# The scaling of a recurrent state moved from GpSimd to VectorE, with VectorE's and ScalarE's work reordered around it

**Trace summary.** The page is one execution under the profiler, slowest core; times in us unless marked ns, Lnnn a source line. Parts: engine busy times, 40 slices in busy tenths (PEclk is TensorE's granted clock), DMA queues, the critical chain, the costliest instruction groups (busy, mean ns, idle before and its releaser), DMA issues. The chain is left out here.

```text
span 2803.4 us, 39194 instructions
## 1 busy us (share of the span) xinstructions
PE 2593.6 (93%) x14872; PEld 2093.9 (75%) x14873; DVE 1854.6 (66%) x2484; ACT 1349.9 (48%) x2028; POOL 548.0 (20%) x501
## 2 busy tenths in 40 slices
PE   8999978888869599999998699889999899999998
PEld 7988846565658488888886688666687688888887
DVE  5542056676654699999997843677778888886314
ACT  5111056666631487777786432346644343343312
POOL 0000035556510110000000510220001334430000
PEclk9999979898989699999999899999999999999999
DMA  5456121111054599999996511010121222333314
GB/s 192 177 196 262 75 76 50 55 42 54 17 184 155 205 401 409 408 411 408 409 412 257 184 57 52 1 61 2 38 100 61 76 82 67 90 90 116 132 49 162
DMA packets 165715, 439.60 MB, mean 157 GB/s; under 512 B 21916, under 2 KB 102225, under 8 KB 152273
## 3 DMA queue, kind: packets, MB, share of 16 engines
q1 hardware_dynamic: 150976, 383.83, 37.3%
q0 software_dynamic: 8848, 33.03, 3.1%
q10 hardware_dynamic: 5760, 20.97, 1.8%
HBM read 358.63 MB, written 79.17 MB: 156 GB/s over the span
## 5 line engine op out<-in xcount | busy, mean ns | idle before, releaser
L135 PE MATMUL psum<-part,expert_x_high 128*128 128x512 f32 x520 | 207.5, 399 | 2.9 <-issue 1.5
L137 PE MATMUL psum<-part,expert_x_low 128*128 128x512 f32 x520 | 203.7, 392 | 0.0
L135 PE MATMUL psum<-project_w_high,high 128*128 128x448 f32 (+1 forms) x512 | 194.6, 380 | 3.5 <-DVE low L399 3.5
L136 PE MATMUL psum<-project_w_low,high 128*128 128x448 f32 (+1 forms) x512 | 193.6, 378 | 0.0
L137 PE MATMUL psum<-project_w_high,low 128*128 128x448 f32 (+1 forms) x512 | 193.5, 378 | 0.0
L130 DVE TENSOR_TENSOR expert_down_low<-expert_down,expert_down_high 128x2048 fp32r<-128x2048 f32 x62 | 139.3, 2288 | 39.6 <-ACT expert_down_high L125 39.6
L130 DVE TENSOR_TENSOR expert_gate_low<-expert_gate,part 128x2048 fp32r<-128x2048 f32 x64 | 143.9, 2288 | 9.9 <-ACT part L125 8.4
L135 PE MATMUL psum<-part,ffn_w_high 128*128 128x512 f32 x352 | 139.0, 395 | 10.7 <-DVE ffn_u L4448 6.3
L130 DVE TENSOR_TENSOR expert_up_low<-expert_up,part 128x2048 fp32r<-128x2048 f32 x64 | 143.8, 2288 | 1.0 <-ACT part L125 1.0
L136 PE MATMUL psum<-ffn_b_low,ffn_w_high 128*128 128x512 f32 x352 | 138.3, 393 | 0.0
L125 ACT ACTIVATE expert_down_high<-expert_down 128x2048 fp32r<-128x2048 f32 x62 | 115.4, 1909 | 19.4 <-ACT expert_y L2443 19.4
(11 more groups left out here) (755 smaller groups left out, 7344.0 us busy)
## 6 DMA issues: line engine op xcount, KB each, us to landing
expert_gate<-in_w_gate_dram SPq DMA_DIRECT2D x32, 2048.0 KB
expert_up<-in_w_up_dram SPq DMA_DIRECT2D x32, 2048.0 KB, 10.1
expert_down<-in_w_down_dram SPq DMA_DIRECT2D x32, 2048.0 KB, 10.8
ffn_w<-in_ffn_w_up_dram SPq DMA_DIRECT2D x44, 512.0 KB, 4.3
y_rows<-expert_y ACTq DMA_DIRECT2D x32, 512.0 KB, 10.9
hidden_rows<-ffn_hidden SPq DMA_DIRECT2D x20, 512.0 KB, 3.1
ffn_hidden<-hidden_rows SPq DMA_DIRECT2D x20, 512.0 KB, 3.8
down_w<-in_ffn_w_down_dram SPq DMA_DIRECT2D x39, 256.0 KB, 2.6
```

Of the source, the lines that this page charges most:

```text
L135: pe.matmul(out, left[0], right[0], start=start, stop=False)
L136: pe.matmul(out, left[0], right[1], start=False, stop=False)
L137: return pe.matmul(out, left[1], right[0], start=False, stop=stop)
```

**Starting point.**

| | before |
|---|---|
| median of three runs | 2805.45 us |
| profiled execution | 2805.14 us, span 2803.4 us |
| TensorE (PE) busy | 2593.6 us, 93% |
| VectorE (DVE) busy | 1854.6 us, 66% |
| ScalarE (ACT) busy | 1349.9 us, 48% |
| GpSimd (POOL) busy | 548.0 us, 20% |
| mean granted TensorE clock | 0.959 |

**Computes.**

```python
def rwkv7_time_mix(feats, mu, w0, w_up, a0, a_up, g_up, k_k, k_a, r_k, gn_gain):
...
    decay = jnp.exp(-jnp.exp(w))
    a = jax.nn.sigmoid(a0 + a_lo @ a_up)
    g = jax.nn.sigmoid(g_lo) @ g_up
    kk = (k * k_k).reshape(B, S, H, N)
    kk = kk / jnp.maximum(jnp.sqrt(jnp.sum(kk * kk, axis=-1, keepdims=True)), 1e-12)
    k = k * (1.0 + (a - 1.0) * k_a)
...
    a_vec = -kk
    b_vec = kk * ah
    def step(state, inp):
        r_t, k_t, v_t, w_t, a_t, b_t = inp
        sa = jnp.einsum('bhvk,bhk->bhv', state, a_t)
        state = state * w_t[:, :, None, :] + sa[..., None] * b_t[:, :, None, :] + v_t[..., None] * k_t[:, :, None, :]
        return state, jnp.einsum('bhvk,bhk->bhv', state, r_t)
...
    y = head_norm(y, gn_gain.reshape(H, N), RWKV_GN_EPS)
    bonus = jnp.sum(rh * kh * r_k[None, None].astype(jnp.float32), axis=-1, keepdims=True) * vh
    return (y + bonus).reshape(B, S, W) * g
```

**Modification.** GpSimd no longer scales the state. VectorE does it in two halves: `reach_on` and the first half after `spread_z(t, 1)`, the second half after `spread_n(t, 2)`. On VectorE `divide_kk`, `rated`, `rated_k`, `rated_b`, `spread_bonus`, `add_to_state`, the first mask and `ret_divide` change places. ScalarE no longer copies the spans out of PSUM: it takes their exponential straight from bank 3, which TensorE may then write only after `reach_ready`. ScalarE also squares the centred `y` ahead of taking `z_last`.

```diff
@@ VectorE: score
-            def score(t, ret_link):
+            def score(t):
                 v.wait_ge(tilde_turned, t * 4 + 2)
                 v.tensor_copy(ar_t[:, :, 0, :], three(bank[3][:], PAIR)).then_inc(fm_odd, 1)
                 v.wait_ge(tilde_turned, t * 4 + 4)
                 v.tensor_copy(k_t_[:], three(bank[6][:], PAIR)).then_inc(fm_odd, 1)
-                if ret_link is not None:
-                    ret_divide(t - 2, ret_link)
...
+            def scale_state(t, u, first):
+
+                v.wait_ge(reach_ready, t + 1)
+                if first:
+                    on = reach[u][:, :, 0]
+                else:
+                    v.wait_ge(q_made, t)
+                    v.tensor_tensor(reach_on[:], reach[1 - u][:, :, 1], reach[u][:, :, 0], ALU.mult).then_inc(reach_ordered, 1)
+                    v.wait_ge(reach_ordered, t)
+                    on = reach_on[:]
+                return on
+
+            def scale_half(h, on):
+                v.tensor_tensor(m0[side(h), :, side(h)], m[side(h)], per_row(on[side(h)], RW_N), ALU.mult).then_inc(m0_ready, 1)
...
@@ VectorE: turn
                 spread_z(t, 1)
+                on = scale_state(t, u, first)
+                scale_half(0, on)
                 spread_n(t, 1)
...
                 spread_n(t, 2)
+                scale_half(1, on)
                 sum_bonus(t)
                 spread_z(t, 3)
+                if not last:
+                    divide_kk(kk_link)
+                    rated_link = rated(*after)
+                spread_n(t, 3)
+                spread_bonus(j, u)
+                spread_z(t, 4)
                 if not first:
                     add_to_state(t - 1)
-                spread_n(t, 3)
-                mask_k(t, 0)
-                spread_z(t, 4)
-                spread_bonus(j, u)
+                if not last:
+                    v.wait_ge(weighed_ready, t + 1)
+                    rated_k(after[1], rated_link)
                 spread_n(t, 4)
                 take_half(t)
                 if not last:
-                    divide_kk(kk_link)
-                    rated_link = rated(*after)
+                    rated_b(rated_link)
+                mask_k(t, 0)
                 mask_k(t, 1)
                 place_half(t)
                 if not last:
-                    v.wait_ge(weighed_ready, t + 1)
-                    rated_k(after[1], rated_link)
-                    rated_b(rated_link)
                     tildes_ba(*after)
...
                     v.wait_ge(m_made, t + 1)
-                    v.wait_ge(m0_ready, 2 * t + 2)
...
-                return None if first else ret_link
+                if not first:
+                    ret_divide(t - 1, ret_link)
...
@@ GpSimd: turn
-                scale_m(t, u)
                 weigh(t, u)
...
@@ ScalarE
-            def take_spans(t):
+            def reach_ends(t, u):
                 act.wait_ge(spans_ready, t + 1)
-                act.activation(spans[:], three(bank[3][:, 0:2 * PAIR], PAIR), ACT.Copy).then_inc(spans_taken, 1)
-
-            def reach_ends(t, u):
-                act.wait_ge(spans_taken, t + 1)
-                if t > 1:
-                    act.wait_ge(reach_ordered, t - 1)
-                act.activation(reach[u][:], spans[:], ACT.Exp, scale=DECAY).then_inc(reach_ready, 1)
+                act.activation(reach[u][:], three(bank[3][:, 0:2 * PAIR], PAIR), ACT.Exp, scale=DECAY).then_inc(reach_ready, 1)
...
                     sigmoid_a(*after)
-                    take_spans(t + 1)
...
                 act.activation(q_fm[:], two_banks(2)[:, :, 0, :], ACT.Copy).then_inc(q_fm_ready, 1)
-                take_last_z(t)
                 if not first:
                     square_rw(t - 1)
+                take_last_z(t)
...
@@ TensorE
                 pe.wait_ge(k_masked[0], t + 1)
+                if not last_turn:
+                    pe.wait_ge(reach_ready, t + 2)
...
                     elif at == "grown3":
                         late(rw_mixed)
                         if not last_turn:
-                            pe.wait_ge(spans_taken, t + 2)
+                            pe.wait_ge(reach_ready, t + 2)
```

More of the change, by code:

```diff
@@ L551, in mix_stage @@
         reach = pair("reach", [P, PAIR, 2])
-        reach_on, spans = st.sb("reach_on", [P, PAIR]), st.sb("spans", [P, PAIR, 2])
+        reach_on = st.sb("reach_on", [P, PAIR])
         m, m0 = st.sb("m", [P, PAIR, RW_N]), st.sb("m0", [P, PAIR, P])
@@ L572, in mix_stage @@
         names = ("late_const kk_order b_order weigh_order rw_order ret_order pool_order "
-                 "lo_ready lo_turned lo_t_ready lifted w_added a_added sg_ready a_ready g_ready spans_ready spans_taken incl_run strict_run "
+                 "lo_ready lo_turned lo_t_ready lifted w_added a_added sg_ready a_ready g_ready spans_ready incl_run strict_run "
                  "exp_ready reach_ready tilde_ready tilde_turned fm_even fm_odd kk_scaled kk_multiplied kk_squared kk_root weighed_ready bonus_summed bonus_ready "
@@ L585, in mix_stage @@
         (late_const, kk_order, b_order, weigh_order, rw_order, ret_order, pool_order,
-         lo_ready, lo_turned, lo_t_ready, lifted, w_added, a_added, sg_ready, a_ready, g_ready, spans_ready, spans_taken, incl_run, strict_run,
+         lo_ready, lo_turned, lo_t_ready, lifted, w_added, a_added, sg_ready, a_ready, g_ready, spans_ready, incl_run, strict_run,
          exp_ready, reach_ready, tilde_ready, tilde_turned, fm_even, fm_odd, kk_scaled, kk_multiplied, kk_squared, kk_root, weighed_ready, bonus_summed, bonus_ready,
@@ L890, in finish_last, with turn @@
                 v.tensor_tensor(y_raw[:], y_raw[:], bonus_v[u][:], ALU.add).then_inc(rw_last, 1)
-            def turn(j, u, first, last, so_far):
+            def turn(j, u, first, last):
                 t = 2 * j + u
                 after = (j + u, 1 - u)
-                score(t, so_far)
+                score(t)
                 spread_z(t, 0)
@@ L974, in _ @@
             tildes_rk(0, 0)
-            link = None
-            for t in range(TT):
-                link = turn(t // 2, t % 2, t == 0, t == TT - 1, link)
+            each_turn(v, turn)
         @block.gpsimd
@@ L1027, in fade_state @@
                     .then_inc(state_faded, 1)
[L1029 to L1046, removed]
             def open_gate(t, u):
@@ L1358, in _ @@
             take_g(0, 0, True)
-            take_spans(0)
             reach_ends(0, 0)
```

**Outcome.** Slower: a run takes 0.57% more time than it did.

The kernel after the change takes 2820.15 us (median of five runs, 2815.73 to 2822.94); the kernel before, over the same runs, 2805.45 us (2804.24 to 2806.71). The ratio is 1.0057, 95% interval 1.0042 to 1.0073: slower by about 16 us (12 to 20). The two medians differ by 14.7 us; all 13 timed executions of the changed kernel lie between 2814.23 and 2828.41 us, and the ratio is used from here on.

A forecast was written before the change was run, and what follows sets the result against it. TensorE's chain through VectorE and ScalarE was taken to bound the eight mixing turns. Six turns at +1.1 us (6.6 us), the first +1.6 and the last +0.9 us sum to +9 us: 2814.5 us, range 2808 to 2821.

The forecast's parts named there:

- The late mask holds TensorE: Tail of each turn: the first mask, behind take_half and rated_b, ends at 611.25, so TensorE's raise_state slips 1.6 us.
- z_last behind the square: Tail on ScalarE: squaring first brings z_last at 618.7, so the transposes of q_fm start 1.1 us later in six turns.
- The scaling falls into VectorE's waits: Mixing stage: VectorE's new scalings, about 0.4 us each by the state addition of the same shape, fall into its waits.
- The forecast's other outcome: Late mask not holding TensorE, y centred 2.7 us sooner, 1.49 us wait gone in six turns: 2796 us; faster 0.10.
- What the change frees is mostly off the path: Mixing stage: GpSimd's two scalings and four operations of about 0.7 us from VectorE's tail lie mostly off TensorE's path.
- The later release of bank 3 is taken up: Mixing stage: release by reach_ready costs TensorE some 0.3 us, which the following wait for ScalarE absorbs.
- First and last turn: Mixing stage: the first turn, with no y to centre, loses 1.6 us; the last, without rated_b, about 0.9 us.

**Why the prediction was right in its direction and too small.**

The prediction was 2814.5 us, 9 us more than before, from delays in the tail of each turn. Measured were about 16 us more (12 to 20). The main cause of the loss is the pair in the tail: the first mask, now behind two other operations of VectorE, and z_last, now behind a square on ScalarE that waits for VectorE. With these two undone the changed kernel takes 0.9992 of the time before instead of 1.0057, 18 us less. The step that failed is the price of the scaling of the state on VectorE: it was said to fall into VectorE's waits and entered the sum with nothing, but TensorE stands 11.8 us, in eight places, for the spread of n that VectorE makes behind it; before it stood 2.1 us for that, in two places. With the scaling undone too the ratio is 0.9941, another 14 us less (8 to 21). How much of these 14 us is waiting and how much the granted clock stays open. In the one profiled execution of each kernel the change costs 11.2 us up to the route stage; 7 us more arise behind it, where nothing was edited, and stay unexplained.

That the size came near is partly luck, as the sum had waits alone and no term for the clock. It added 1.1 us to a middle turn. In the profiles TensorE waits 3.0 us longer per turn, over the six turns from the first update of the state to the seventh (62.5 against 44.6 us), and 1.6 us of that comes back in its busy time (250.2 against 259.7 us), at a granted clock of 0.95 against 0.90.

- **The late mask holds TensorE: right.** It was said to hold the product with the state (`raise_state`) for 1.6 us. The trace has TensorE idle 1.53 us before it in seven turns and 0.86 us in the last. With the mask alone put back early the time fell by 0.30%, 8 us, and TensorE's idle time over six turns by 10.3 us. (The forecast's end of this mask, 609.28 + 0.7 + 1.23, is 611.21 and not 611.25, which changes nothing.)
- **z_last behind the square: right.** The transposes were to start 1.1 us later. TensorE waits 1.10 us for z_last in six turns, and from the join of the blocks (`half`) to the transposes the turn is 1.3 us longer. With ScalarE's order alone put back that wait was gone and the time fell by 0.21%, 6 us, which by itself is not clear of noise.
- **The scaling falls into VectorE's waits: wrong, and this is the term that was mis-sized.** It was priced at about 0.4 us a half by the addition to the state of the same shape, which takes 418 ns in the trace. But that addition has one operand in PSUM, and in the turn shown no operation of GpSimd runs beside it. The scaling has both operands in SBUF and runs beside GpSimd, and takes 1262 ns at the median, 416 ns at the shortest. Two rows of GpSimd in the changed kernel show with what it meets:

```profile
592.23 2.49 POOL L1089 TENSOR_TENSOR mix_abrb<-mix_abrb,mix_strict_incl 128x512 f32<-128x512 f32 x2
594.69 1.25 POOL L1034 TENSOR_TENSOR mix_q_fm<-mix_feat,mix_k 128x512 f32<-128x512 f32 x1
```

  and VectorE's at the same time:

```profile
593.93 0.82 DVE L810 TENSOR_TENSOR mix_reach_on<-mix_reach 128x4 f32<-128x4 f32 x1
594.78 1.45 DVE L816 TENSOR_TENSOR mix_m<-mix_m,mix_reach_on 64x256 f32<-64x256 f32 x1
596.25 0.88 DVE L782 COPY mix_xe<-psum 32x256 f32<-32x256 f32 x2
```

  The tiny product of four columns ends at 594.75, when GpSimd's mask ends (594.72); the scaling ends at 596.23, 0.29 us after GpSimd's next operation (595.94). The spread of n behind them comes so late that TensorE stands 1.54 us for it. Of the 16 scalings 14 end 0.27 to 0.30 us after the GpSimd operation that was running when they began, whether they took 1.48 or 0.42 us. In the last turn, where both engines begin within 0.03 us, the scalings take 0.42 us and GpSimd's two operations 1.51 and 1.56 us, against 1.32 and 1.26 us in the turn shown. The product for `p_t`, with one operand in PSUM, takes 0.69 us at 597.16 beside a busy GpSimd, as long as in the kernel before. The Trainium skill, page "SBUF — State Buffer", section "Who interferes with whom", says that a VectorE instruction with two inputs in SBUF contends with a GpSimd instruction that reads SBUF, that the port pair which the two engines share is an exclusive lock, and that the order of issue decides who is blocked; these rows agree. With the scaling alone put back on GpSimd the kernel gave back 4 us (not clear of noise; TensorE's waits for the spread of n fell from 11.8 to 2.1 us), and 14 us where the tail was already mended. The forecast's other outcome, in which the tail holds nothing, was 2796 us; with mask and order mended the ratio of 0.9992 gives 2803 us, 7 us more. Those 7 us are a net: with the scaling undone as well the ratio gives 2789 us, so the scaling adds 14 us where the forecast had nothing, and the rest of the change gains 7 us more than it had.
- **What the change frees is mostly off the path: wrong.** Four operations taken out of VectorE's tail entered the sum only as 1.4 us inside it. With the three costs undone, the rest of the change makes the kernel 0.59% faster than before, about 17 us. The forecast saw a gain (the 1.49 us wait for q_t that would go) as the other outcome, at 9 us; the change held it and paid more than it for the three costs. That the wait makes the gain is not shown: in the profile of that kernel TensorE's idle time over six turns is only 2.4 us less than before, and its busy time 6.7 us less. Three of its turns, at a granted clock of 0.96, took 47.55 to 47.79 us; two, at 0.90, took 51.25 us, as long as before (51.18 us at 0.90). So there the gain comes with the clock, and which of the moved operations brings it was not tested.
- **The later release of bank 3 is taken up: the wait was mis-sized, the rest fits.** TensorE waits 1.55 us there, with 0.3 us forecast as its cost. The step behind it still waits 1.16 us for ScalarE; before, the waits of this stretch were 0.43, 1.12 and 1.53 us, so their sum falls from 3.1 to 2.7 us. In the kernel with the three costs undone waits at this place remain (6.8 us in five places), and it is faster all the same. No run took this wait away alone.
- **First and last turn.** +1.6 and +0.9 us were forecast. In the profile the first update of `m` came at 420.50 instead of 420.79, so no loss shows in the first turn, and the last turn, counted to the final transposes of y, took 50.81 instead of 46.58 us. These are single readings, and the low clock falls elsewhere in each.

**What to carry to other kernels.**

An operation that moves from GpSimd to VectorE is priced by rows with its own kind of operands and with GpSimd busy beside it: two operands in SBUF took 1.26 us at the median here, and 0.42 us where GpSimd's operation was about to end, or began after it. In a program that runs in order, whatever another engine waits for goes ahead of what is only due later, and ahead of what itself waits. A change that loses can hold a gain: take its costs out one by one and also together. Set TensorE's idle time and its granted clock beside each time, because here half of the added waits came back through the clock, and a wait that went did not always shorten the turn.

**What was not expected of the hardware.**

VectorE's blocked operations show no idle time in the trace, only a longer duration, so the list of waits leaves them out: the product of four columns takes 811 ns at least, and `ret_divide`'s product 1778 ns at the median, where it took 772 ns in its old place. In the turn shown it starts at 581.06, just behind GpSimd's first operation on y (581.02 to 582.29), which VectorE's operation ahead of it had released, and ends at 582.84.

The granted clock also moved. In stretches of 5 us of the turn shown (us; busy us of PE, PEld, DVE, ACT and POOL with counts; clock; DMA), before and then after:

```profile
587.00:592.00 5.00, 4.03 (x34) 1.75 (x35) 2.39 (x5) 1.34 (x4) 4.69 (x7) 0.58 0.41 166
...
607.00:612.00 5.00, 5.00 (x102) 3.79 (x98) 3.06 (x5) 1.46 (x3) 0.00 (x0) 0.88 0.25 94
```

```profile
598.00:603.00 5.00, 3.54 (x31) 2.91 (x30) 4.11 (x9) 4.53 (x9) 4.76 (x5) 0.65 0.01 3
603.00:608.00 5.00, 4.88 (x39) 2.02 (x38) 2.17 (x4) 1.62 (x4) 4.25 (x4) 0.67 0.00 0
```

Before, TensorE fell to the lower level (1.2 GHz) after 1.50 us of waiting, and again late in the turn. After, it fell once, behind waits of 1.54 and 0.69 us, and the sums that feed the decays then took 2.05 us instead of 1.10 us. Later in that turn waits of 1.55, 1.16, 1.53 and 1.10 us were followed by no fall. Over the six middle turns the mean is 0.90 before and 0.95 after. Turns of the changed kernel with a clock of 0.97 took 51.05 to 52.25 us, those at 0.94, the one shown among them, 53.18 and 53.80 us. So part of the waits was paid back by the clock, and a cost read off one turn need not come back in full. The executions of one kernel show it too: the kernel before ran from 2802.46 us at a mean clock of 0.961 to 2810.94 us at 0.956. What in a turn decides whether the clock falls, these runs do not show.
